# Both input projections of a hybrid encoder layer as three fp32r products, in two sweeps over the rows

## The edit

Rows and weights of both projections are split into a high part (rounded to fp32r) and a low part (the rest), and each f32 product becomes three fp32r products: high by high, high by low, low by high. The pairs are swept twice: first all of u, then all of q, k and v, in another order of pairs; the split rows stay in four slots, and the sample pair's are stored to memory and loaded again for the end of the second sweep. ScalarE makes full and high rows in two passes from the turned rows, VectorE the low ones by subtraction; the weights are split the same way. ScalarE takes over the row norm of pairs 1 to 4. q and k are squared from PSUM and copied out already scaled by their norm, one copy a head, in place of a product on VectorE; GpSimd keeps only its half of the rotation. The second adaLN set's weights have places of their own during the first sweep and its products stand between that sweep's; the third set's follow the last projection. The taps are dealt out anew: 42 or 44 a pair in the first sweep, seven a tile in the second, and of the third span 8 in place of 20 ahead of the attention.

```diff
             return (p + NPAIR - 1) % NPAIR
 
+        H_SLOT = (0, 1, 2, 3, 0)
+        SECOND = (2, 3, 1, 4, 0)
+        SECOND_SLOT = (2, 3, 1, 0, 1)
+
         def tile(q):
-            return 2 * pair(q // 2) + q % 2
+            return 2 * pair(SECOND[q // 2]) + q % 2
...
+            sp.wait_ge(h_lo_ready, 4)
+            for i, h in enumerate((h_hi, h_lo)):
+                sp.dma_start(h_kept_s[i], h[H_SLOT[0]][:, :, :].bitcast(F32)).then_inc(h_kept, 16)
...
+            sp.dma_start(w_qkv[:, 0:FIRST_QKV, :], w_view[:, 0:FIRST_QKV, 0:NQKV]).then_inc(wqkv_loaded[0], 16)
+            sp.wait_ge(u_ready, CC * (NPAIR - 1) + 2)
...
+                    sp.wait_ge(qkv_ready, 2 * NT - 4)
                 if k == 2:
-                    sp.wait_ge(u_ready, CC * NPAIR)
-                if k == 5:
                     sp.wait_ge(qkv_ready, 2 * NT)
-                sp.dma_start(ada2[k][:, :], ada_view[k, :, ada_cols(1)]).then_inc(ada_loaded[k // 2], 16)
-            for k in range(KC):
-                if k < KC - 1:
-                    sp.wait_ge(ada_used, (KC - 1) + k + 1)
-                else:
-                    sp.wait_ge(rows_ready, 2)
...
+            def norm_x(p):
+                act.wait_ge(x_recip, p + 1)
+                for a in range(2):
+                    act.activation(x_in[:, a, :], x_in[:, a, :], ACT.Copy, scale=rs_x[:, a:a + 1]).then_inc(x_normed, 1)
...
+                for out in (h_full, h_hi):
+                    for c in range(2):
+                        k = 2 * i + c
+                        last = act.activation(out[H_SLOT[p]][:, k, :], bank(turn_bank(p, i))[:, 256 * c:256 * (c + 1)], ACT.Identity,
+                                              scale=a1[:, k, g:g + 1], bias=mod[:, SHIFT1 + k, g:g + 1])
                 last.then_inc(t_free[n % 2], 1)
...
+            def wu_high(h):
+                act.wait_ge(wu_loaded[h], (32, 64)[h])
+                for k in range(KC):
+                    act.activation(wu_hi[h][k][:, :], wu_raw[h][k], ACT.Copy).then_inc(win_hi_ready, 1)
...
+
+            def scaled_q(q):
+                a = q % 2
+                act.wait_ge(q_recip, q + 1)
+                if q >= 2:
+                    n = turn_at["q", q - 2] + 2
+                    act.wait_ge(t_ready[n % 2], n // 2 + 1)
+                for h in range(NH + NKV):
+                    src = bank(4 + a)[:, HD * h:HD * (h + 1)] if h < NH else bank(6 + a)[:, HD * (h - NH):HD * (h - NH + 1)]
+                    last = act.activation(qk[a][:, h, :], src, ACT.Copy, scale=rs_q[:, a, h:h + 1])
+                last.then_inc(qkv_copied, 1)
...
+            def first_u(half):
+
+                pair_of = (2 * half, 2 * half + 1)
+                for part in range(2):
+                    for i in pair_of:
+                        if half and part == 0:
+                            pe.wait_ge(u_gated, i - 1)
+                        c = 256 * part + P * (i % 2)
+                        for k in range(KC):
+                            if i == pair_of[0] and part == 0:
+                                pe.wait_ge(win_hi_ready, KC * half + k + 1)
+                                if half == 0:
+                                    pe.wait_ge(h_lo_ready, k // 2 + 1)
+                            for j, h in enumerate((h_hi, h_lo)):
+                                pe.matmul(u_out(i, part), wu_hi[half][k][:, c:c + P], h[H_SLOT[0]][:, k, :], start=(k == 0 and j == 0), stop=False)
+                    if half and part:
+                        for i in range(4):
+                            turn_x(1, i)
+                    for i in pair_of:
+                        c = 256 * part + P * (i % 2)
+                        for k in range(KC):
+                            if i == pair_of[0] and part == 0:
+                                pe.wait_ge(win_lo_ready, KC * half + k + 1)
+                            last = pe.matmul(u_out(i, part), wu_lo[half][k][:, c:c + P], h_hi[H_SLOT[0]][:, k, :], start=False, stop=(k == KC - 1))
+                        if part:
+                            last.then_inc(u_ready, 1)
...
+            def project_u(p, i):
                 n = CC * p + i
-                if n >= 2:
-                    pe.wait_ge(u_gated, n - 1)
-                col = DC * part + P * i
+                if i == 0:
+                    pe.wait_ge(h_lo_ready, 4 * p + 4)
+                pe.wait_ge(u_gated, n - 1)
+                half = i // 2
+                for part in range(2):
+                    c = 256 * part + P * (i % 2)
+                    for k in range(KC):
+                        for j, (w, h) in enumerate(((wu_hi, h_hi), (wu_hi, h_lo), (wu_lo, h_hi))):
+                            last = pe.matmul(u_out(n, part), w[half][k][:, c:c + P], h[H_SLOT[p]][:, k, :],
+                                             start=(k == 0 and j == 0), stop=(k == KC - 1 and j == 2))
...
+            def project_qkv(q, part):
+                a, slot = q % 2, SECOND_SLOT[q // 2]
+                b, c0, n = ((4 + a, 0, DA), (6 + a, DA, 2 * DKV))[part]
                 for k in range(KC):
-                    last = pe.matmul(bank(2 + n % 2)[:, 256 * part:256 * part + 256], w_u[:, k, col:col + P],
-                                     h_t[:, (p + 1) % 2, k, :], start=(k == 0), stop=(k == KC - 1))
-                if part == 1:
-                    last.then_inc(u_ready, 1)
-
-            def project_qkv(p, a):
-                q = 2 * p + a
-                if q >= 2:
-                    pe.wait_ge(qkv_copied, 2 * q - 2)
-                for b, c0, n in ((4 + a, 0, DA), (6 + a, DA, 2 * DKV)):
-                    for k in range(KC):
-                        last = pe.matmul(bank(b)[:, 0:n], h_t[:, (p + 1) % 2, k, P * a:P * (a + 1)], w_qkv[:, k, c0:c0 + n],
-                                         start=(k == 0), stop=(k == KC - 1))
-                    last.then_inc(qkv_ready, 1)
+                    if q == 0 and part == 0:
+                        pe.wait_ge(win_lo_ready, 2 * KC + k + 1)
+                    rows = slice(P * a, P * (a + 1))
+                    for j, (h, w) in enumerate(((h_hi, wqkv_hi), (h_hi, wqkv_lo), (h_lo, wqkv_hi))):
+                        last = pe.matmul(bank(b)[:, 0:n], h[slot][:, k, rows], w[:, k, c0:c0 + n],
+                                         start=(k == 0 and j == 0), stop=(k == KC - 1 and j == 2))
+                last.then_inc(qkv_ready, 1)
...
+            first_u(1)
+            SET1_AT = {(1, 1): (0,), (1, 2): (1,), (1, 3): (2, 3), (2, 1): (4,), (2, 3): (5,), (3, 1): (6,), (3, 2): (7,)}
+            for p in range(1, NPAIR):
+                for i in range(CC):
+                    project_u(p, i)
+                    if i in (1, 2) and p + 1 < NPAIR:
+                        turn_x(p + 1, 2 * i - 2)
+                        turn_x(p + 1, 2 * i - 1)
+                    for k in SET1_AT.get((p, i), ()):
+                        mod_step(1, k, ada1[k], 2)
+                    if (p, i) == (NPAIR - 1, 0):
+                        mod_turn(1, SET_TURN_BANK[1])
+
...
+            pe.wait_ge(mod_ready, 2)
+            for q in range(NT):
+                if q >= 2:
+                    pe.wait_ge(qkv_copied, q - 1)
+                if q == 2 * (NPAIR - 1):
+                    pe.wait_ge(h_kept, 64)
+                project_qkv(q, 0)
+                if q >= 2:
+                    turn_q(q - 2, 0)
+                    turn_q(q - 2, 1)
+                project_qkv(q, 1)
+                if q >= 2:
+                    turn_q(q - 2, 2)
+                if q == 1:
+                    pe.wait_ge(u_gated, CC * NPAIR)
+                    mean(0)
+                if q == 6:
+                    variance(0)
+            for i in range(3):
+                turn_q(NT - 2, i)
+            for k in range(2):
+                mod_step(2, k, ada2[k], 3)
+            for i in range(3):
+                turn_q(NT - 1, i)
+            pe.wait_ge(qkv_copied, NT)
+            for n in range(4):
+                gate_row(n)
+            mod_step(2, 2, ada2[2], 3)
+            mod_step(2, 3, ada2[3], 3)
...
+            def h_low(p, i):
                 n = turn_at["x", p] + i
-                dve.wait_ge(t_ready[n % 2], n // 2 + 1)
-                for c in range(2):
-                    k = 2 * i + c
-                    last = dve.tensor_scalar(h_t[:, (p + 1) % 2, k, :], bank(turn_bank(p, i))[:, 256 * c:256 * (c + 1)], a1[:, k, g:g + 1],
-                                             mod[:, SHIFT1 + k, g:g + 1], ALU.mult, ALU.add)
-                last.then_inc(t_free[n % 2], 1)
-
-            def low_out(p, a, i):
-                t = tile(2 * p + a)
-                n = turn_at["q", p, a] + i
-                dve.wait_ge(high_ready, 3 * (2 * p + a) + i + 1)
+                dve.wait_ge(t_free[n % 2], n // 2 + 1)
+                s, k = H_SLOT[p], slice(2 * i, 2 * i + 2)
```

(194 more changed lines are left out.)

328 lines of the change are left out of this document (160 added, 168 removed).

## What the kernel has to compute

```python
mod = jax.nn.silu(c) @ ada_w + ada_b          # six sets of 1,024
h = rms_norm(x, norm_mix) * (1 + scale1) + shift1
q, k, v, u = jnp.split(h @ w_in, [D_ATTN, D_ATTN + D_KV, D_ATTN + 2 * D_KV], axis=-1)
q = apply_rope(rms_norm(q.reshape(b, s, N_HEADS, HEAD_DIM), q_norm), cos, sin)
k = apply_rope(rms_norm(k.reshape(b, s, N_KV_HEADS, HEAD_DIM), k_norm), cos, sin)
attn_out = blocked_gqa_attention(q, k, v)
conv_out = conformer_conv(u, ...)             # value * sigmoid(gate), 31 taps a channel, layer norm, silu
x = x + gate1 * (concat(attn_out, conv_out) @ w_out)
h2 = rms_norm(x, norm_ffn) * (1 + scale2) + shift2
x = x + gate2 * expert_choice_ffn(h2, ...)    # 16 experts, 1024 x 1024 weights, top-k rows
```

## Baseline

| | |
|---|---|
| median of 3 runs | 1515.67 us (1515.4 to 1516.76) |
| the profiled execution's own time | 1516.17 us |
| its span in the profile | 1514.4 us |
| TensorE busy | 1430.2 us (94%) |
| VectorE busy | 1105.7 us (73%) |
| ScalarE busy | 796.0 us (53%) |
| GpSimd busy | 208.7 us (14%) |
| chain that ended last | TensorE 88%, VectorE 5%, DMA 2%, ScalarE 2% |

### Its profile

How to read it: one execution, slowest core, us unless ns; L and a number is a source line. 1 busy time by engine, 2 the same in 40 slices (tenths; PEclk the granted TensorE clock), 3 DMA queues, 4 the chain that set the end, 5 groups by cost and what they waited for, 6 DMA issues and landing times.

```text
span 1514.4 us, 27024 instructions
## 1 busy us (share of the span) xinstructions
PE 1430.2 (94%) x10041; PEld 1076.2 (71%) x10041; DVE 1105.7 (73%) x1565; ACT 796.0 (53%) x1283; POOL 208.7 (14%) x211
## 2 busy tenths in 40 slices
PE   4999999979999989997599999999999999999996
PEld 1777787637888867775377777777777777777774
DVE  1258888988868886347777878778787787877874
ACT  2222222138777773224465676656766567665671
POOL 0022022100000001221102211122111211112100
PEclk8999999999999999998699999999999999999998
DMA  9400001273000001326779898898888988889851
GB/s 361 150 1 28 29 1 56 104 285 114 1 2 2 2 29 62 132 99 224 288 250 316 288 294 290 277 316 290 292 292 275 320 290 287 295 273 319 294 184 18
DMA packets 113682, 281.31 MB, mean 186 GB/s; under 512 B 10581, under 2 KB 16825, under 8 KB 110552
## 3 DMA queue, kind: packets, MB, share of 16 engines
q1 hardware_dynamic: 105944, 259.54, 48.4%
q0 software_dynamic: 7680, 20.98, 6.0%
HBM read 259.51 MB, written 20.97 MB: 185 GB/s over the span
## 4 chain that ended last, share of the span: by engine, by line
PE 88%; DVE 5%; DMA 2%; ACT 2%; POOL 1%; issue 1%; SPq 1%; DVEq 0%; ACTq 0%; POOLq 0%
PE banks L1434 13%; PE banks L1439 12%; PE banks L1435 11%; PE banks L1459 11%; PE banks L1121 9%; PE banks L1317 6%; PE banks L1132 6%; PE banks L1248 4%; PE banks L1273 4%; PE banks L1258 4%; DMA w_u<-in_w_in 2%; DVE c_t L1659 1%; PE banks L1492 1%; PE banks L1466 1%; PE banks L1330 1%
## 5 line engine op out<-in xcount | busy, mean ns | idle before, releaser
L1985 DVE TENSOR_TENSOR low<-raw,high 128x1024 fp32r<-128x1024 f32 x384 | 447.8, 1219 | 1.0
L972 ACT ACTIVATE high<-raw 128x1024 fp32r<-128x1024 f32 x384 | 380.9, 1053 | 7.4 <-issue 6.6
L1659 DVE SCALAR_TENSOR_TENSOR c_t<-a_t,taps,c_t 128x256 f32<-128x256 f32 (+2 forms) x360 | 215.1, 660 | 0.5
L1434 PE MATMUL banks<-high,x_hi 128*128 128x512 f32 x512 | 208.6, 407 | 0.0
L1435 PE MATMUL banks<-high,x_lo 128*128 128x512 f32 x512 | 200.2, 391 | 0.0
L1439 PE MATMUL banks<-low,x_hi 128*128 128x512 f32 x512 | 158.5, 391 | 1.1 <-DVE low L1985 1.1
L1121 PE MATMUL banks<-h_t,w_u 128*128 128x256 f32 x640 | 145.6, 386 | 2.9 <-DMA w_u<-in_w_in 2.9
L1121 PEld LDWEIGHTS banks<-h_t,w_u 128*128 128x128 f32 x640 | 122.6, 194 | 19.2 <-DMA w_u<-in_w_in 3.1
L1434 PEld LDWEIGHTS banks<-high,x_hi 128*128 128x128 f32 x512 | 96.1, 188 | 32.8 <-issue 13.6
L1459 PE MATMUL banks<-raw,xs_t 128*32 128x256 f32 x2048 | 118.5, 384 | 0.0
L1439 PEld LDWEIGHTS banks<-low,x_hi 128*128 128x128 f32 x512 | 96.1, 188 | 22.4 <-DVE low L1985 1.5
(11 more groups left out here) (228 smaller groups left out, 2126.0 us busy)
## 6 DMA issues: line engine op xcount, KB each, us to landing
raw<-in_w_gate SPq DMA_DIRECT2D x128, 512.0 KB, 4.5
raw<-in_w_up SPq DMA_DIRECT2D x128, 512.0 KB, 5.5
raw<-in_w_down SPq DMA_DIRECT2D x64, 1024.0 KB, 4.9
ada<-in_ada_w SPq DMA_DIRECT2D x24, 1024.0 KB, 8.5
w_u<-in_w_in SPq DMA_DIRECT2D x4, 1024.0 KB, 18.1
x_in<-in_x_prompt SPq DMA_DIRECT2D x4, 1024.0 KB, 4.9
w_out_sb<-in_w_out SPq DMA_DIRECT2D x1, 4096.0 KB, 13.1
x_again<-in_x_prompt SPq DMA_DIRECT2D x4, 1024.0 KB, 5.8
```

Source lines behind the costliest of these rows:

```text
L972: act.activation(high[c % RING][:, :], raw[ph][:, k, :], ACT.Copy).then_inc(hi_ready, 1)
L1434: pe.matmul(bank(b + h), s_hi_k, w_high[:, half], start=(k == 0), stop=False)
L1659: dve.scalar_tensor_tensor(out=c_t[s][:, c, :], in0=a_t[:, c, bass.ds(k + o, n)], scalar=taps[:, c, bass.ds(k, 1)], in1=c_t[s][:, c, :], o ...
L1985: dve.tensor_tensor(low[ph][:, k, :], raw[ph][:, k, :], high[c % RING][:, :].bitcast(F32), ALU.subtract).then_inc(lo_ready, 1)
```

## Forecast, written ahead of the run

It took TensorE to bound the kernel up to the scores, VectorE close behind; scores 26 us earlier, less 2 to 3 us for taps moved into the attention, gave 1492 us, 8 in 10 between 1475 and 1509.

## Timing with the edit

Change in run time: +0.15%.

The changed kernel takes 1519.62 us (median of 20 runs, 1517.52 to 1520.51) against 1517.03 us before, measured beside it: a ratio of 1.0015, with an interval of 1.0008 to 1.0022. It is 0.15% slower where 1.6% faster was forecast. The profiled execution has a span of 1515.9 us, before 1514.4 us.

The account below looks back on a forecast made before the run.

Parts of the forecast that it names:

- VectorE would not follow: Before the scores: the change takes about 32 us of work from VectorE and adds about 32 us, leaving its work the same.
- a tile of the second sweep would take 11 to 12 us: Second sweep: each tile's chain through VectorE, ScalarE and GpSimd, seven taps filling waits, takes 11 to 12 us against TensorE's 9.
- the 32 us estimated: Before the scores: the 44 subtractions for low parts add about 32 us to VectorE.
- VectorE's idle time, about 45 us between 80 us and the scores: Between 80 and 343 us: only this idle time can be won; scores come at about 317 us, 26 us earlier.
- The tail's 28 taps: After the last tile: some 28 taps of the first prompt span follow, with its statistics and 6 MB of third adaLN set.
- bound by TensorE up to the scores: Up to the first attention scores at 343 us: TensorE bounds the kernel, with VectorE close behind.
- TensorE alone could reach them near 285 us: Before the scores: with the second adaLN set inside the sweeps, TensorE by itself could reach the scores near 285 us.
- TensorE's saving, 59 us forecast: Both projections: fp32r products at 0.11 us per 256 columns save 33 us on gate and value, 26 on q, k, v.
- The way to slower that was named: fp32r stationary loads not hidden behind 256 columns: 1,200 products at about 0.19 us give back 100 us, near 1552 us; slower 0.11.
- the 12 taps that moved into the attention: In the attention, where TensorE leads: these taps take 2 to 3 us off the gain.

## Review

### Why the prediction was wrong

The forecast was 1492 us, 25 us faster; the kernel got 0.15% slower, 1519.62 against 1517.03 us.

**The cause.** The change takes 44 us of products off TensorE (242 to 198 us), but VectorE's work stays the same (231 us up to the first score maximum, before 230 us), and from the second sweep on VectorE and the rounds through it set the time. So only 13.5 us came out up to the last projection product (264.1 to 250.6 us from the first product on), and they were lost again: the first product stands 3.1 us later, behind the splits, and the stretch from the last product to the first score maximum grew by 11.1 us (44.8 to 55.9 us). The first maximum stands at 344.7 us, before at 344.0 us. That TensorE's saving buys next to nothing in the second sweep was shown: with 27 us more of its products left out there the period of a tile stayed at 10.9 us and the kernel got only 3 us faster; with VectorE's 70 taps of that sweep left out the period fell to 9.44 us, TensorE led the chain, and the kernel got 9.7 us faster. In the first sweep it is the other way: with 31 us of TensorE's products left out the kernel got 20 us faster.

**Where the 44 us went,** worked out from the two traces and so only rough. Up to the last product 13.5 us came out. Another 14 us went into waits of TensorE, 17 us in place of 2.5 us: 6.7 us for the second pair's split rows, 2.7 us for the late rows of the last pair (loading them earlier gave 3.3 us), 7.3 us in the second sweep. And 13 us went to products that stood behind the last projection before and now stand in the sweeps: the second adaLN set, 9 us, and the first span's mean and variance, 3.5 us. Some 3 us aren't placed. Taking those products out of the tail bought nothing there, as far as the chain of waits tells: of the 45 us behind the last product the chain before held 1.7 us of TensorE.

The tail grew in three places: the last tile's round took 14.4 us in place of 10.2 us; its turns, with 5.6 us of the third adaLN set's products ahead of them on TensorE, 11.6 us in place of 6.6 us; the taps and scalings behind them, 28 taps in 14.9 us first, 29.8 us in place of 28.1 us.

**Right: VectorE would not follow, its work would stay the same, and a tile of the second sweep would take 11 to 12 us.** The work is the 231 and 230 us above; the 44 subtractions took 30.4 us against the 32 us estimated; the tile took 10.9 us.

**The step that failed: that more than half of VectorE's idle time, about 45 us between 80 us and the scores, would be won, which put the scores at 317 us.** None of it was, and the forecast gave no working for the share. From 80 us to the first score maximum VectorE was idle 264 - 222 = 42 us before and 264.7 - 208.5 = 56 us after; its busy time there fell by 13.5 us, as more of its work, the same in sum, came before 80 us. The idle time changed its place: 29 us in the first sweep, 17 us in the second up to the last rotation, 11 us behind it. The first sweep has 42, 42, 44 and 22 taps beside its last four pairs (not 42 or 44 beside each), and TensorE needs more time than that. So VectorE stood idle 29 of the 113 us from the second pair on, while 98 of the 248 taps were left for the second sweep and the tail, where VectorE leads. The deal of the taps was in the diff and was counted for the second sweep, but not against the length of the first. The tail's 28 taps were named, but no price for the tail stands in the forecast.

**A premise that failed as well: that the kernel was bound by TensorE up to the scores,** so that TensorE alone could reach them near 285 us with the second adaLN set moved up. In the chain before, the last 45 us of that time hold 1.7 us of TensorE.

**Mis-sized: TensorE's saving, 59 us forecast and 44 us measured.** The sum took 0.11 us for an fp32r product of 256 columns, from the 128-column turns; it is 0.12 us, 10 us more over the 960 products of value and gate. q, k and v were put at 78 us, where the forecast's own prices (0.23 and 0.11 us) make 82 us; they took 83 us. The wait before the second pair (6.7 us) and the late load (3.5 us by the first product of the second sweep) weren't in the sum. So the second sweep began at 185 us; 115 us of products, 7 us of turns and 9 us of the second adaLN set, begun at 38 us, would have had it at 169 us.

**Only partly the cause: the order of the taps.** With 22 of the tail's 28 taps moved into the first sweep the kernel was 7 us faster than as changed, not the 11.7 us that they took in the tail (14.91 to 3.26 us): the first sweep grew by 4 us, as the last pair's low rows, which TensorE waits for, stand behind the taps on VectorE. With the last pair's load and the last tile's turns moved forward as well it came to 1508.14 us, 0.9946 of the kernel before. Then VectorE waited 10 us for the mean's products behind the third adaLN set on TensorE. So another order of the same work takes some 10 us off the changed kernel, which leaves it 8 us under the kernel before where 25 us were forecast; that the rest can be had was not shown.

**The way to slower that was named** (stationary loads that 256 columns can't hide, 0.19 us a product) did not occur: products with a fresh 128x128 stationary tile start every 0.12 us. And the 12 taps that moved into the attention cost under 1 us and not 2 to 3: from the first score maximum to the end is 1171.2 us, before 1170.4 us, in the two traces.

### What to carry to other kernels

When a sweep is cut in two, cost each part by each engine, not the stage as a whole: a saving on one engine counts only in the part that this engine bounds, and filler work must be dealt to the part in which its engine waits. Moving work out of a stretch that its engine doesn't bound buys nothing there and costs time where it lands. A chain through three engines for each tile is free while another engine's longer work covers it; give that work a sweep of its own and the chain becomes the pace. To tell which engine paces a loop, take away a good part of one engine's work and look at the period, not only at the total. And compare two kernels between the same two events, here the last projection product and the first score maximum: a cut at another event in each kernel hides that the sweeps got shorter and the tail longer.

### What the runs showed of the hardware

GpSimd's four rotation products of one tile took 3.48 us beside VectorE's taps and 2.84 us without them (timeline of GpSimd, first as changed, then with the taps left out):

```profile
230.34 3.48 POOL L666 TENSOR_TENSOR rot<-qk,rope_s 128x256 f32<-128x256 f32 x4 [7.43 <-ACT qk L831]
```

```profile
227.88 2.84 POOL L666 TENSOR_TENSOR rot<-qk,rope_s 128x256 f32<-128x256 f32 x4 [6.62 <-ACT qk L831]
```

The Trainium skill ("SBUF — State Buffer", section "SBUF: two separate sides") says that GpSimd and a VectorE instruction with two SBUF inputs share one pair of ports, which the one that starts first holds for its whole instruction. The taps have two such inputs, and the 0.64 us agrees with the direction of it; in the kernel before, where VectorE had no taps beside the last tile's rotation, GpSimd's part took 2.80 us. What else slows GpSimd no run here separates.

TensorE's waits also cost clock. In the 14.4 us behind the last projection product it was busy 2.7 us. From 304.7 to 310.3 us the granted clock was 0.50, the lower of its two levels, 1.2 and 2.4 GHz, and eight adaLN products took 1.87 us there that took 0.99 us in the first sweep at a granted clock of 1.00. Over the 41.5 us after the last rotation it was busy 26 us at a mean granted clock of 0.78. The Trainium skill ("TensorE: Matmul & The Clock Gate", section "What's actually happening") has the throttled state as the default that activity lifts; the rows agree in that the clock fell where TensorE idled. So part of what TensorE saves in products it pays back in the tail, where its work stands between waits.
